# One rounding and one subtraction per 128x2048 weight piece instead of two of 128x1024

**Trace summary.** How to read it: one execution, slowest core, us unless ns; L and a number is a source line. 1 busy time by engine, 2 the same in 40 slices (tenths; PEclk the granted TensorE clock), 3 DMA queues, 4 the chain that set the end, 5 groups by cost and what they waited for, 6 DMA issues and landing times.

```text
span 863.3 us, 11959 instructions; the slowest of 8 cores (849.2 to 863.3 us)
## 1 busy us (share of the span) xinstructions
PE 749.1 (87%) x3316; PEld 552.6 (64%) x3316; DVE 715.3 (83%) x823; ACT 638.4 (74%) x807; POOL 0.2 (0%) x4
## 2 busy tenths in 40 slices
PE   3699999999899999999999868778787788777776
PEld 2467687887688878877778655556555455444443
DVE  4888788799997688997779899899888788888685
ACT  3866778879896698987677676667777667766665
POOL 0000000000000000000000000000000000000000
PEclk9999999999999999999999999979999999999999
DMA  8999999999999899999999999999999999999995
GB/s 246 315 318 299 339 329 335 339 309 310 321 292 321 273 316 342 340 300 299 293 308 336 342 343 337 330 310 328 339 348 345 324 335 347 343 320 342 341 299 174
DMA packets 41823, 274.67 MB, mean 318 GB/s; under 512 B 4640, under 2 KB 5024, under 8 KB 9888
## 3 DMA queue, kind: packets, MB, share of 16 engines
q1 hardware_dynamic: 41760, 273.92, 96.2%
HBM read 273.64 MB, written 0.26 MB: 317 GB/s over the span
## 4 chain that ended last, share of the span: by engine, by line
PE 47%; DMA 33%; DVE 9%; ACT 5%; issue 4%; SPq 1%; DVEq 0%; ACTq 0%
DMA raw<-in_w 33%; PE bank L1019 12%; PE bank L1020 11%; DVE wlo L645 7%; PE bank L985 6%; PE bank L987 5%; PE bank L986 5%; ACT whi L411 4%; PE bank L1040 3%; DVE parts L682 1%; PE bank L1125 1%; PE bank L1105 1%; PE bank L1106 1%; PE bank L992 1%; SPq L383 0%
## 5 line engine op out<-in xcount | busy, mean ns | idle before, releaser
L645 DVE TENSOR_TENSOR wlo<-raw,whi 128x1024 fp32r<-128x1024 f32 x498 | 583.7, 1220 | 95.8 <-ACT whi L411 91.5
L411 ACT ACTIVATE whi<-raw 128x1024 fp32r<-128x1024 f32 x498 | 498.6, 1053 | 175.4 <-DMA raw<-in_w 173.0
L1019 PE MATMUL bank<-whi,h_parts 128*128 128x512 f32 x256 | 112.4, 439 | 39.8 <-DVE wlo L645 39.5
L1019 PE MATMUL bank<-whi,own_parts 128*128 128x512 f32 x288 | 117.4, 408 | 3.3 <-DVE wlo L645 3.3
L1020 PE MATMUL bank<-wlo,own_parts 128*128 128x512 f32 x288 | 114.1, 396 | 0.0
L985 PE MATMUL bank<-whi,parts 128*128 128x512 f32 x256 | 101.3, 396 | 6.0 <-DVE wlo L645 4.4
L1020 PE MATMUL bank<-wlo,h_parts 128*128 128x512 f32 x256 | 103.7, 405 | 0.0
L1019 PEld LDWEIGHTS bank<-whi,h_parts 128*128 128x128 f32 x256 | 49.9, 195 | 83.0 <-issue 75.6
L987 PE MATMUL bank<-wlo,parts 128*128 128x512 f32 x256 | 99.9, 390 | 0.0
L986 PE MATMUL bank<-whi,parts 128*128 128x512 f32 x256 | 99.8, 390 | 0.0
L1019 PE MATMUL bank<-whi,parts 128*128 128x512 f32 x128 | 56.2, 439 | 26.7 <-DVE wlo L645 21.4
(11 more groups left out here) (166 smaller groups left out, 682.5 us busy)
## 6 DMA issues: line engine op xcount, KB each, us to landing
raw<-in_w SPq DMA_DIRECT2D x249, 1024.0 KB, 11.5
raw<-in_w SPq DMA_DIRECT2D x28, 256.0 KB, 13.3
ctx_raw<-in_mem_t SPq DMA_DIRECT2D x4, 512.0 KB, 10.6
ctx_raw<-in_x_t SPq DMA_DIRECT2D x4, 512.0 KB, 8.3
own_raw<-in_own_t SPq DMA_DIRECT2D x1, 528.0 KB, 5.5
late<-in_late SPq DMA_DIRECT2D x1, 256.0 KB, 11.5
out<-out_sb SPq DMA_DIRECT2D x2, 128.0 KB, 7.0
col<-in_col SPq DMA_DIRECT2D x1, 203.0 KB, 2.5
```

Source lines behind the costliest of these rows:

```text
L411: act.activation(whi[:, n % HI_RING, s], raw[:, n % RING, s], ACT.Copy).then_inc(hi_ready, 1)
L645: dve.tensor_tensor(lo[:, s], src[:, s], hi[:, s].bitcast(F32), ALU.subtract).then_inc(lo_ready, 1)
L1019: pe.matmul(acc(b, 0), lhs, hi[:, kk, :], start=first, stop=False)
```

**Timings so far.**

| what | value |
|---|---|
| time, median of 3 runs | 864.64 us (861.95 to 866.0) |
| the profiled execution | 864.81 us, span 863.3 us on its slowest core |
| spans of the 8 cores | 849.2 to 863.3 us, granted clock 0.975 to 0.987 |
| PE busy | 749.1 us (87%) |
| DVE busy | 715.3 us (83%) |
| ACT busy | 638.4 us (74%) |
| read from HBM | 273.64 MB, 317 GB/s over the span with what is written |

**Computes.**

```python
h = _rms(x, norm1_g)
proj = h @ w_in                     # conv, attention and gate inputs
o_conv = y_conv @ w_conv_out
o_fox = _forgetting_attention(fq, fk, fv, log_f) @ w_fox_out
o_mem = _memory_attention(mq, mem, mem_norm_g, w_mem_kv, ...) @ w_mem_out
merged = g[:, :, 0] * o_conv + g[:, :, 1] * o_fox + g[:, :, 2] * o_mem
x = x + merged @ w_out
h2 = _rms(x, norm2_g)
x = x + jnp.square(jax.nn.relu(h2 @ w_up)) @ w_down
```

**Modification.** Except for the `FINE` pieces, ACT rounds a whole piece in one instruction and DVE subtracts a whole piece in one. The semaphores `hi_ready` and `lo_ready` count pieces. ACT waits until all of the piece four before is used, where it waited per half. PE waits once per piece, for all of it. Loads, matmuls, the order of the work and the `FINE` pieces are as before.

```diff
--- before.py
+++ after.py
@@ -85,9 +85,9 @@
 FINE = [0] + list(range(N - 6, N))
 
 
-def halves_up_to(n, h):
-
-    return HALVES * sum(m not in FINE for m in range(n)) + h + 1
+def pieces_up_to(n):
+
+    return sum(m not in FINE for m in range(n)) + 1
 
 
 def uses(n, h=HALVES - 1):
@@ -396,6 +396,13 @@
         @block.scalar
         def _(act):
             def split_hi(n):
+                if n not in FINE:
+                    if n >= HI_RING:
+
+                        act.wait_ge(used, uses(n - HI_RING))
+                    act.wait_ge(landed[n % RING], 16 * landings(n))
+                    act.activation(whi[:, n % HI_RING, :], raw[:, n % RING, :], ACT.Copy).then_inc(hi_ready, 1)
+                    return
                 for h in range(HALVES):
                     if n >= HI_RING:
 
@@ -405,10 +412,6 @@
                             s = slice(COLS * kk, COLS * (kk + 1))
                             act.wait_ge(fine_landed[n][kk], 16)
                             act.activation(whi[:, n % HI_RING, s], raw[:, n % RING, s], ACT.Copy).then_inc(fine_hi, 1)
-                    else:
-                        s = slice(HALF * h, HALF * (h + 1))
-                        act.wait_ge(landed[n % RING], 16 * landings(n))
-                        act.activation(whi[:, n % HI_RING, s], raw[:, n % RING, s], ACT.Copy).then_inc(hi_ready, 1)
 
             def small_root(i):
                 act.wait_ge(var_ready, i + 1)
@@ -639,10 +642,8 @@
                         dve.wait_ge(fine_hi, PK * FINE.index(n) + kk + 1)
                         dve.tensor_tensor(lo[:, s], src[:, s], hi[:, s].bitcast(F32), ALU.subtract).then_inc(fine_lo, 1)
                     return
-                for h in range(HALVES):
-                    s = slice(HALF * h, HALF * (h + 1))
-                    dve.wait_ge(hi_ready, halves_up_to(n, h))
-                    dve.tensor_tensor(lo[:, s], src[:, s], hi[:, s].bitcast(F32), ALU.subtract).then_inc(lo_ready, 1)
+                dve.wait_ge(hi_ready, pieces_up_to(n))
+                dve.tensor_tensor(lo, src, hi.bitcast(F32), ALU.subtract).then_inc(lo_ready, 1)
 
             def small_var(i):
                 dve.wait_ge(ss_made, i + 1)
@@ -973,8 +974,8 @@
                     k = PK * at + kk
                     if n in FINE:
                         pe.wait_ge(fine_lo, PK * FINE.index(n) + kk + 1)
-                    elif kk % HALF_KT == 0:
-                        pe.wait_ge(lo_ready, halves_up_to(n, kk // HALF_KT))
+                    elif kk == 0:
+                        pe.wait_ge(lo_ready, pieces_up_to(n))
                     first, last = k == 0, k == last_k
                     if kind in HEAVY:
                         if kk == 0:
```

**Outcome.** New time over old: 1.0142, so slower.

The kernel with whole-piece instructions took 876.22 us (median of 4 runs, 875.27 to 878.14), against 865.32 us for the kernel before (median of 4 runs, 861.95 to 916.09; 864.64 without the one of 916.09). With that one left out it took 1.0142 times as long (95% interval 1.0104 to 1.018): slower by 12 us. The profiled execution took 875.66 us, its span was 874.1 us on core 6, and the eight cores lay between 868.2 and 874.1 us. The forecast was 866.5 us with a range of 860 to 875.

The account below looks back on a forecast made before the run. The prediction took the weight stream, and in the first 500 us almost as much TensorE, as the bound. It put +3 us for PE's little slack and -1 us for the lighter DVE, forecasting 866.5 us, range 860 to 875.

Parts of the forecast that it names:

- likeliest case of no change: Whole kernel: time within 0.5% of the kernel before, chance 0.50; slower by over 0.5% had 0.37, faster 0.13.
- What bounds the kernel: Where the change acts: the weight stream, 338 GB/s from 600 to 700 us, and in the first 500 us almost as much TensorE.
- What is saved: One instruction per piece on DVE and ACT: some 18 and 25 us over 249 pieces, nearly all off the path.
- The 1 us that it hoped to gain from the lighter DVE: Around 500 to 600 us, where DVE is busy 91%, its lighter load was put at -1 us.
- What is delayed: Per piece: first product 4.2 instead of 2.3 us after landing, release 1.6 us later, absorbed by the load queue where DMA limits.
- the term of +3 us for "where PE has little slack": Where PE has little slack, its waits for DVE get longer and a few reach the path: +3 us.
- Its way to the other side: DVE as hidden limit at 91% busy and in crowded stretches: saved time shortens them, 858 us; faster by over 0.5%: 0.13.

**Why the prediction was wrong in its size.**

The change lets ACT round and DVE subtract a whole 128x2048 weight piece in one instruction, and PE waits for the whole piece. The prediction said 866.5 us (860 to 875); the kernel took 876.22 us against 864.64 (865.32 with one execution of 916.09 us in it), a ratio of 1.0142. Its likeliest case of no change fell, and the time lies above the range.

**The main cause.** Every piece becomes usable for PE later, and while the heavy pieces (24 matmuls instead of 8) are in the stream, PE and the loads are both near their limit, so what PE loses there isn't made up. The kernels tried one by one are judged by the mean span of their cores at a granted clock of 0.97 or more. With PE's wait for the whole piece alone, all instructions of ACT and DVE left in halves, it went from 859.5 to 866.9 us, +7.4. With DVE's subtraction whole as well it was 873.5, +14.0, and with ACT's rounding whole too, which is all of the change, 871.2, +11.7 (10.9 to 13.2, by which executions of before it is compared with). ACT's whole-piece rounding alone, with the halves kept behind it, cost 3.1 us. The parts don't add up, but the loss grows with the delay of a piece's first product after its landing: by the lengths of the instructions in the traces this is 0.9 us for the kernel that loses 3.1 us, 1.1 for the one that loses 7.4, 1.9 for the whole change and 2.0 for the one that loses 14.0. In the trace PE idles 4.6 us between 80 and 470 us before and 12.2 us after, and the last attention matmul by values starts 12.2 us later, of 13.7 us at the end.

**What bounds the kernel.** The prediction named the weight stream after 600 us and, in the first part, TensorE almost as much. That held: from 600 to 700 us the stream moves 338 GB/s before and 339 after, while from 100 to 200 us, where PE was busy 97.5 of 100 us before, PE falls to 95.5 and the stream from 330 to 311 GB/s.

**What is saved.** It put whole instructions at 2.29 us on DVE and 1.9 on ACT, some 18 and 25 us of busy time in all, off the path. The trace has 2290 and 1915 ns, and 16.2 and 23.9 us less busy time. The 1 us that it hoped to gain from the lighter DVE doesn't show: with whole pieces only after the last heavy one the mean span was 1.7 us longer, not shorter. The Trainium skill, VectorE: DVE Perf Modes, in its section on the TRN2 errata, has an f32 tensor_tensor add at (N+151)/0.96 ns, 2291 ns for 2048 elements; this trace agrees, with 2290 for the subtraction.

**What is delayed.** It said that the first product comes 4.2 instead of 2.3 us after the landing and the release 1.6 us later, and that the queue of loads absorbs this where the stream is the limit. In the light part that held: the stretch from the last attention matmul to the end is 389.1 us before and 390.6 after, and the time from issue to landing shrank from 11.0 to 10.4 us in the mean of the cores (11.5 to 10.6 on the slowest). The release 1.6 us later is that of a light piece, with 8 matmuls behind the first product.

**The step that failed** is the term of +3 us for "where PE has little slack": it measured 12. The prediction took it that PE's waits for DVE get longer and that a few of them reach the path. On the slowest cores there were 4 such waits between 80 and 470 us before, 5.1 us in all, and 11 after, 11.0 us in all: at least seven of them were new. ACT's queue also holds the evacuations, which wait for PE, so behind them ACT and DVE can start the next piece only just in time, however far the loads are ahead. At one such place PE went from a light to a heavy piece without a gap before; after, it idled 0.75 us, since DVE started 2.03 instead of 1.18 us after the rounding and PE had to let all 2.29 us of the subtraction pass. That queue effect is read from the traces and wasn't tried by a run. At another place a wait of 0.9 us grew to 2.24 us and was followed by 3.4 us at the 1.2 GHz level (matmuls 0.43 us apart instead of 0.23); the clock lost from 80 to 470 us went from 2.1 to 3.8 us. The prediction reckoned the ring of six loads as the slack; by the traces, the slack that counted was how early ACT gets to a piece.

**Its way to the other side**, a crowded DVE that gains from the saved time (858 us), had no part: DVE's busy time fell by 16.2 us and the kernel slowed.

**What the rivals came to.** ACT's wait for a whole buffer of the ring of four, alone, gave 859.4 us against 859.5: nothing, and the kernel of 873.5 us has this wait as it was. A release of the ring of six later by half of the next piece cost 6.2 us, but only 3.0 of that before the last attention matmul, where the change loses 12.2, so by itself it is a minor part. My own expectation that such a delay costs next to nothing was wrong too. How much of the 7.4 us of PE's wait is its start and how much the release that follows from it wasn't separated, nor were 2.9 of the 12.2 us placed.

**What to carry to other kernels.**

Joining two instructions saves their fixed cost on the engine (here 0.07 to 0.1 us per piece) and doubles the grain of the hand-over (here 1 to 2 us per piece); in this kernel, where both engines had idle time, only the second counted. Look for the stretch in which the consumer has no slack, and for what else stands in the producer's in-order queue: as the traces here read, a deep ring of loads doesn't cover a producer that itself waits for the consumer. Where an engine's load must fall, the consumer's wait is better left fine: PE's coarser wait alone cost 7.4 us, and ACT's whole rounding with the halves kept behind it 3.1.

**What the runs showed of the hardware.**

Two ACT roundings of 128x1024 back to back take 2.01 us though each alone is recorded with 1.053, and one of 128x2048 takes 1.915, so 0.1 us is all that joining saves. The Trainium skill, ScalarE: Activation LUTs, in its section What ACT_TABLE_LOAD costs, says that back-to-back ACTIVATEs overlap by about 93 ns; the pair here agrees, with 2 x 1.053 - 2.01 = 0.096 us. A wait of 2.24 us in PE's work was followed, after about 1.2 us of matmuls at 2.4 GHz, by 3.4 us at 1.2 GHz. The same wait doesn't always do it: at the same piece another core waited 2.25 us and stayed at 2.4 GHz, and after the wait of 2.6 us in the kernel before four cores fell to 1.2 GHz and four did not. That a later release of a ring of six costs 6.2 us, although loads land 11 us after issue against 3.1 us for a piece, I hadn't expected.
